# State columns in a tile of their own, and the next stage's first work ahead of the last tile's norm sums

### What does this kernel compute?

```
D_MODEL, SEQ, DEC_SEQ, D_FF = 1024, 2048, 16, 2816

def rmsnorm(x, g):
    y = xf * rsqrt(mean(xf * xf, axis=-1) + EPS); return y * g

def swiglu(h, wg, wu, wd):
    return (silu(h @ wg) * (h @ wu)) @ wd

def even_mixer(h, ...):
    xa, gb, gc, q, k, v, fl = split(h @ w_in)
    ca, new_sconv = causal_dwconv(gc * xa, sconv_ctx, conv_w)   # new_sconv: the last 2 columns
    ya = gb * ca
    c = cumsum(log_sigmoid(fl + b_f))
    yb = softmax(q k^T * HD_B**-0.5 + c_q - c_k, causal) v      # 8 heads x 64
    y = concat([ya, yb]) @ w_out

def odd_mixer(h, ...):
    u, vv, ga, gb = split(h @ w_in)
    u = gelu(u); vv = layernorm(gelu(vv))
    yc = u * spatial_gate(vv, ws, bs)
    yd = silu(layernorm(causal_dwconv(ga * sigmoid(gb), ctx, dw) + dw_b))
    y = concat([yc, yd]) @ w_out
```

### Which lines change?

Three things are changed. First, the convolution's last columns are copied into a small tile `sst`, and the state goes to memory from there; the attention's ACT and DVE programs no longer wait for the state or the forget rows to be out (DVE does before its first normalised output), the ones that the value buffers need are written by GpSimd (POOL) instead of DVE, and the forget rows are computed some units earlier and asked for from memory ahead of the last state and of most of the weights queued behind them. Second, at five stage ends (FFN 0, even mixer, FFN 1, FFN 2, odd mixer) each engine does the first work of the next stage ahead of the fifth tile's norm: one convolution unit, two gate/up tiles, or four units of the odd mixer's `u` projection. Third, the odd mixer's first six `u` units use six PSUM banks in place of two, in a new order of units. The diff, cut:

```diff
-U_JOBS = [("u", cc, t) for cc in range(4) for t in range(5)]
-UV_ORDER = U_JOBS[:5]
+U_JOBS = [("u", cc, t) for cc, t in ((0, 0), (0, 1), (0, 2), (1, 0), (1, 1), (1, 2), (0, 3), (1, 3), (0, 4), (1, 4))]
+U_JOBS += [("u", cc, t) for cc in (2, 3) for t in range(5)]
+U_BANK = [2, 3, 0, 1, 4, 5] + [2 + n % 2 for n in range(6, 20)]
+UV_ORDER = U_JOBS[:6]
...
+EARLY = 2
...
+        sst = arena[:, ARENA_W - 528:ARENA_W - 512]
...
+        vone_words = [arena[:, off_v + 1632 * k:off_v + 1632 * (k + 1)].rearrange("p (j n) -> p j n", j=17)[:, :, 32:64] for k in range(3)]
...
-            def tail(k, tile_fn):
+            def tail(k, tile_fn, next_stage=None):
                 for t in range(5):
                     tile_fn(t)
                     if t >= 1:
                         norm_tile(k, t - 1)
+                if next_stage is not None:
+                    next_stage()
                 norm_tile(k, 4)
 
+            def gu(i, gi, fl, t):
+                f = GROUPS[gi][0] + fl
+                w = wA(("wgu", i, f))
+                if t == 0:
+                    pe.wait_ge(*of("load", "wgu", i, f))
+                b = count["gu"] % 2
+                count["gu"] += 1
+                take(b, ("sg", i, f, t))
+                proj(b, w[:, 0], t, xn, [0, 2, 3, 5][i] if f == 0 else None).then_inc(*sig(f"ps{b}", "gate", i, f, t))
+                if f == i == 0 and t < 4:
+                    norm_tile(0, t + 1)
+                take(2 + b, ("h", i, f, t))
+                proj(2 + b, w[:, 1], t, xn).then_inc(*sig(f"ps{2 + b}", "up", i, f, t))
+
+            def ffn_first(i):
+                for kind, gi, fl, t in ffn_steps(i)[:EARLY]:
+                    gu(i, gi, fl, t)
...
-                        tail([1, 3, 4, 6][i], tile_fn)
+                        tail([1, 3, 4, 6][i], tile_fn, [lambda: conv_tile(0, 0), lambda: ffn_first(2), odd_first, None][i])
...
-                tail(2, tile_fn)
+                tail(2, tile_fn, lambda: ffn_first(1))
+
+            def conv_tile(cc, t):
+                b = (5 * cc + t) % 2
+                w3 = []
+                for m in range(3):
+                    flat = 3 * cc + m
+                    if t == 0:
+                        pe.wait_ge(*of("load", "ewa", flat // 2))
+                    w3.append(wA(("ewa", flat // 2))[:, flat % 2])
+                take(b, ("xa", cc, t))
+                proj(b, w3[0], t, xn, 1 if cc == 0 else None).then_inc(*sig(f"ps{b}", "pxa", cc, t))
+                take(2 + b, ("u", cc, t))
+                proj(2 + b, w3[1], t, xn).then_inc(*sig(f"ps{2 + b}", "pgc", cc, t))
+                take(4 + b, ("ya", cc, t))
+                proj(4 + b, w3[2], t, xn).then_inc(*sig(f"ps{4 + b}", "pgb", cc, t))
...
-                        if (cc, t) == (1, 3):
+                        if (cc, t) != (0, 0):
+                            conv_tile(cc, t)
+                        if (cc, t) == (1, 2):
                             forget_sums()
-                        if (cc, t) == (3, 1):
+                        if (cc, t) == (2, 4):
                             forget_rows()
...
+                        if h == 0 and s == 0:
+                            pe.wait_ge(*of("vone", 2))
...
+            def odd_u(i, t):
+                if t == 0 and i % 2 == 0:
+                    pe.wait_ge(*of("load", "owa", i // 2))
+                b = U_BANK[U_JOBS.index(("u", i, t))]
+                take(b, ("uT", i, t))
+                proj(b, wA(("owa", i // 2))[:, i % 2], t, xn, 4 if i == 0 else None).then_inc(*sig(f"ps{b}", "pu", i, t))
+
+            def odd_first():
+                for _, i, t in UV_ORDER[:4]:
+                    odd_u(i, t)
...
+                ffn_first(3)
                 norm_tile(5, 4)
...
+            def tail(k, x_ready, next_stage=None, first=0):
+                for t in range(first, 4):
+                    norm_tile(k, t, x_ready)
+                norm_squares(k, 4, x_ready)
+                if next_stage is not None:
+                    next_stage()
+                norm_rstd(k, 4)
+
+            def ffn_first(i):
+                ffn_silus(i, 0, EARLY)
...
-                        elif (cc, t) in ((2, 1), (2, 3), (3, 0)):
-                            k = [(2, 1), (2, 3), (3, 0)].index((cc, t))
+                        elif (cc, t) in ((1, 4), (2, 1), (2, 3)):
+                            k = [(1, 4), (2, 1), (2, 3)].index((cc, t))
...
-                for k in range(3):
-                    act.wait_ge(*of("cp out", k))
-                act.wait_ge(*of("scs out", 3))
-                act.wait_ge(*of("scp out", 3))
...
+            def norm_ends(k, final=False, next_stage=None):
+                if k == 1:
+                    forget_start()
+                for c in range(DC):
+                    norm_part(k, 3, c, final)
+                if next_stage is not None:
+                    next_stage()
+                for c in range(DC):
+                    if (k, c) == (1, 4):
+                        conv_u(0, 1)
+                        conv_finish(0, 0)
+                    norm_part(k, 4, c, final)
...
+                            dve.wait_ge(*of("u", cc, 4))
+                            dve.tensor_copy(out=sst[:, 4 * cc:4 * cc + 2], in_=ub[:, SEQ:SEQ + 2]).then_inc(*sig("lfd", "sst", cc, 0))
+                            dve.tensor_copy(out=sst[:, 4 * cc + 2:4 * cc + 4], in_=ub[:, 2 + SEQ + NS:4 + SEQ + NS]).then_inc(
+                                *sig("lfd", "sst", cc, 1))
...
-                    if cc >= 2:
-                        dve.wait_ge(*of("scp out", cc - 2))
-                        dve.wait_ge(*of("scs out", cc - 2))
...
             def even_attn():
-                for k in range(3):
-                    dve.wait_ge(*of("cp out", k))
-                dve.wait_ge(*of("scs out", 3))
-                dve.wait_ge(*of("scp out", 3))
-                for k in range(3):
-                    dve.memset(Vb[k][:, :, 64:128], 1.0).then_inc(*sig("vone", "vone", k))
...
+                    if h == 0 and Q == 0:
+                        for k in range(3):
+                            dve.wait_ge(*of("cp out", k))
...
-                for t in (3, 4):
-                    for c in range(DC):
-                        norm_part(5, t, c)
+                norm_ends(5, False, lambda: ffn_first(3))
...
-            load(n_aug, n_even)
+            load(n_aug, n_aug + 2)
+            pool.wait_ge(*of("acc", 3, 4, 2))
+            for k in range(3):
+                pool.memset(vone_words[k], ONES).then_inc(*sig("vones", "vone", k))
+                pool.wait_ge(*of("vone", k))
+            for h in range(2):
+                pool.wait_ge(*of("c in", h))
+                pool.wait_ge(*of("cs in", h))
+            load(n_aug + 2, n_even)
...
-                    sp.wait_ge(*of("scs out", cc - 2))
...
-                ub = uC[cc % 2]
                 rs = slice(cc * 128, (cc + 1) * 128)
-                sp.wait_ge(*of("u", cc, 4))
-                sp.dma_start(out=scp_o[rs, :], in_=ub[:, SEQ:SEQ + 2]).then_inc(*dsig(f"scp_out{cc % 2}", "scp out", cc))
-                sp.dma_start(out=scs_o[rs, :], in_=ub[:, 2 + SEQ + NS:4 + SEQ + NS]).then_inc(
+                sp.wait_ge(*of("sst", cc, 1))
+                sp.dma_start(out=scp_o[rs, :], in_=sst[:, 4 * cc:4 * cc + 2]).then_inc(*dsig(f"scp_out{cc % 2}", "scp out", cc))
+                sp.dma_start(out=scs_o[rs, :], in_=sst[:, 4 * cc + 2:4 * cc + 4]).then_inc(
...
-            state_out(3)
+
+            def forget_in(h):
+                if h >= NQ:
+                    sp.wait_ge(*of("s", h - NQ, NSTEP - 1))
+                sp.dma_start(out=Ka[h % NQ][64:67, 0:SEQ], in_=cpc[0, :, 16 * h:16 * h + 16, :].rearrange("k j t -> k (j t)")).then_inc(
+                    *dsig(f"c_in{h % 4}", "c in", h))
+                sp.dma_start(out=Ka[h % NQ][64:67, SEQ:NT], in_=cps[h]).then_inc(*dsig(f"cs_in{h % 4}", "cs in", h))
...
+            forget_in(0)
+            forget_in(1)
+            state_out(3)
```

More of the change, by code:

```diff
@@ L847, in even_attn @@
                 even_out()
+            def odd_u(i, t):
[7 more added lines that the diff above has]
+                    odd_u(i, t)
             def odd_v():
-                n = 0
-                for kind, i, t in UV_ORDER:
+                for kind, i, t in UV_ORDER[4:]:
                     if kind == "u":
[L853 to L860, removed]
+                        odd_u(i, t)
                     else:
@@ L1077, in ffn @@
                         norm_squares(0, t + 2, x_loaded, range(6))
-                for t in range(5):
-                    norm_tile([1, 3, 4, 6][i], t, lambda c, t: ("res", i, LG, c, t))
+            def ffn(i):
+                ffn_silus(i, EARLY if i > 0 else 0, 5 * NF)
+                tail([1, 3, 4, 6][i], lambda c, t: ("res", i, LG, c, t), [lambda: conv_xa(0, 0), lambda: ffn_first(2), None, None][i])
             def first_tap(cc, t):
@@ L1090, in first_tap, with conv_xa @@
```

(65 more changed lines are left out.)

171 lines of the change are left out of this document (57 added, 114 removed).

### Where does the old version spend its time?

One profiled execution on the slowest core, in us unless ns is written; L12 is line 12 of the kernel. 1 busy time (PEld: TensorE's weight loads), 2 busy tenths in 40 slices (PEclk: granted clock), 3 DMA queues, 4 the chain that ended last, 5 costly groups with the idle time before them and its releaser, 6 DMA issues.

```text
span 2742.6 us, 45958 instructions; the slowest of 8 cores (2728.6 to 2742.6 us)
## 1 busy us (share of the span) xinstructions
PE 2606.1 (95%) x15779; PEld 1450.2 (53%) x15779; DVE 1229.3 (45%) x2261; ACT 760.4 (28%) x1451; POOL 247.7 (9%) x366
## 2 busy tenths in 40 slices
PE   7999999997898889999999999999999889999998
PEld 3555555454454445555555555555545545555554
DVE  4333243656657635233243633324376752424426
ACT  5110102323766653111101411010253351010113
POOL 2320210040000000000000000000001200000000
PEclk9999999998999999999999999999999989999999
DMA  6531323253023301321213032122272572131113
GB/s 156 90 68 32 72 35 68 47 63 67 21 47 56 76 32 24 58 39 31 43 25 54 13 54 47 24 51 36 68 195 61 134 143 51 24 62 32 27 32 124
DMA packets 120827, 163.29 MB, mean 60 GB/s; under 512 B 50624, under 2 KB 91488, under 8 KB 120096
## 3 DMA queue, kind: packets, MB, share of 16 engines
q0 software_dynamic: 49728, 90.14, 21.0%
q1 hardware_dynamic: 69728, 68.50, 8.8%
q10 hardware_dynamic: 1152, 1.70, 0.2%
HBM read 209.19 MB, written 39.52 MB: 91 GB/s over the span
## 4 chain that ended last, share of the span: by engine, by line
PE 87%; DMA 4%; DVE 3%; issue 3%; ACT 2%; SPq 1%; POOL 1%; ACTq 0%; DVEq 0%; POOLq 0%
PE ps L593 87%; DVE arena L1541 1%; DMA xT<-x_kept 1%; DVE arena L1335 1%; DMA yd_phases<-arena 1%; SPq L2150 1%; DMA scs<-arena 1%; DMA xT<-xT_in 0%; ACT arena L1161 0%; DMA vv<-arena 0%; POOL arena L1848 0%; DMA xT<-arena 0%; ACT arena L1174 0%; DMA yT<-arena 0%; ACT arena L1055 0%
## 5 line engine op out<-in xcount | busy, mean ns | idle before, releaser
L593 PE MATMUL ps<-arena,poolA 128*128 128x416 bf16 (+1 forms) x8480 | 1521.2, 340 | 34.0 <-ACT xT L1141 14.7
L593 PEld LDWEIGHTS ps<-arena,poolA 128*128 128x128 bf16 x8480 | 831.7, 98 | 697.7 <-issue 60.1
L593 PE MATMUL ps<-arena,poolB 128*128 128x416 bf16 (+2 forms) x4128 | 719.9, 333 | 8.7 <-ACT arena L1279 7.0
L1370 DVE TENSOR_TENSOR arena<-ps,arena 128x416 bf16<-128x416 f32 (+1 forms) x440 | 258.5, 588 | 945.1 <-PE ps L593 945.1
L1073 ACT ACTIVATE arena<-ps 128x416 bf16<-128x416 f32 (+1 forms) x440 | 226.4, 515 | 1416.8 <-PE ps L593 1415.2
L593 PEld LDWEIGHTS ps<-arena,poolB 128*128 128x128 bf16 x4128 | 395.2, 98 | 319.5 <-issue 17.3
L1359 DVE SCALAR_TENSOR_TENSOR xT<-ps,xT 128x416 f32<-128x416 f32 (+1 forms) x640 | 375.5, 587 | 206.4 <-PE ps L593 206.2
L593 PE MATMUL ps<-xT 128*128 128x128 bf16 (+4 forms) x848 | 196.9, 309 | 27.8 <-DVE arena L1541 10.0
L1541 DVE TENSOR_REDUCE arena<-ps 128x1 f32<-128x512 f32 (+2 forms) x320 | 174.0, 601 | 52.2 <-PE ps L593 50.6
L1880 POOL DMA_DIRECT2D poolA<-wgu x88 | 48.2, 549 | 1594.9 <-PE ps L593 1548.7
L1335 DVE SCALAR_TENSOR_TENSOR arena<-xT,pv_sb,arena 128x416 bf16<-128x416 f32 (+3 forms) x280 | 172.3, 648 | 41.2 <-ACT arena L1057 39.1
(11 more groups left out here) (152 smaller groups left out, 833.1 us busy)
## 6 DMA issues: line engine op xcount, KB each, us to landing
poolA<-wgu POOLq DMA_DIRECT2D x88, 512.0 KB, 5.2
poolB<-wd POOLq DMA_DIRECT2D x88, 256.0 KB, 8.0
xT<-xT_in SPq DMA_DIRECT2D x32, 208.0 KB, 13.8
yT<-arena SPq DMA_DIRECT2D x32, 208.0 KB, 2.0
toeplitz<-arena SPq DMA_DIRECT2D x32, 160.0 KB, 6.3
poolA<-ewa POOLq DMA_DIRECT2D x10, 512.0 KB, 8.8
xT<-toeplitz SPq DMA_DIRECT2D x4, 1280.0 KB, 18.3
x_kept<-xT SPq DMA_DIRECT2D x4, 1248.0 KB, 5.5
```

What stands on the lines that cost most here:

```text
L593: return pe.matmul(out, lhsT=lhsT, rhs=rhs, start=start, stop=stop, skip_group_check=True)
L1370: dve.tensor_tensor(out=hT[gi % 2][:, fl, t0:t0 + m], in0=PS[2 + b][:, :m], in1=sg[b][:, :m], op=ALU.mult).then_inc(*sig("h", "h", i, f, t))
```

### What were the times without the change?

| | before |
|---|---|
| time, median of 3 (us) | 2745.95 (2742.86 to 3064.14) |
| profiled execution (us) | 2744.17 |
| its span on the slowest core (us) | 2742.6 |
| spans of the eight cores (us) | 2728.6 to 2742.6 |
| granted TensorE clock, cores' means | 0.980 to 0.983 |
| PE busy | 2606.1 us, 95% |
| DVE busy | 1229.3 us, 45% |
| ACT busy | 760.4 us, 28% |
| POOL busy | 247.7 us, 9% |
| share of PE in the chain that ended last | 87% |

### What was expected?

TensorE, busy for 95% of the span, bounds the kernel. Gains of 21.5, 14 and 1.4 us, gross 37, less 4 us, take 2744 to 2711 us profiled, 2712 for the median, range 2699 to 2730.

### Did it help?

Run time went down by 1.1%.

| | before | after |
|---|---|---|
| median (us) | 2747.53 (4 runs) | 2716.56 (4 runs) |
| ratio to before | | 0.9887, 95% interval 0.9862 to 0.9912 |
| span of the profiled execution, slowest core (us) | 2742.6 | 2710.1 |
| spans of the eight cores (us) | 2728.6 to 2742.6 | 2704.3 to 2710.1 |
| granted TensorE clock, cores' means | 0.980 to 0.983 | 0.985 to 0.988 |

The change makes the kernel 31.0 us faster (2747.53 x 0.0113), a real gain that is smaller than 2%. One execution of each kernel came out near 3000 us with one die at a lower clock; it counts in the medians and not in the ratio.

What follows compares the result with a forecast made beforehand.

Steps and rivals of the forecast that it cites:

- 4 us of new waits: Whole kernel: 4 us taken off the gain for two more ACT table loads, late key rows and weights, and DVE's fuller order.
- The stage ends: Five stage ends: TensorE's wait for the first square, slow sums and slow matmuls go, 4.3 us each, 21.5 us.
- small remainder: Matmuls behind the fifth tile's sums at a stage end: slow for a moment, some 0.5 us more to win.
- extra table loads: FFN starts: two more ACT table loads of 1.28 us, mostly hidden.
- The fifth end: Odd mixer's end: counted like the other four stage ends, 4.3 us to win.
- The attention's start: Attention's start: TensorE's gap of 14.68 us goes, 14 us, and 1.4 us for the eight matmuls behind it.
- nothing there waits any more for a transfer that started late: Attention's start: with the state in its own tile, no wait for a late transfer remains; 14 us counted.
- The other side: Next stages and attention's start: late fifth tile makes TensorE wait over 8 us inside each stage, weights come late; 2755 us.

### Why was the prediction right?

**What it said.** The kernel would go from 2746 to 2712 us (2699 to 2730), since PE bounds it and stands still in few places: 4.3 us at each of five stage ends, 15.4 us at the attention's start, less 4 us of new waits. It took 2716.56 us, 31.0 us less than before (ratio 0.9887, interval 0.9862 to 0.9912). Direction, size and range hold.

**The main cause.** TensorE (PE) no longer stands still while ScalarE (ACT) squares the fifth tile at four stage ends, nor at the attention's start until the small state transfers have landed. Of the 31 us about 20 come from the next stage's work ahead of the fifth tile's squares and about 10 from the attention's start. With the early work alone taken out again, the kernel kept 10.5 us of its gain (ratio 0.9962, interval 0.9949 to 0.9974). With the wait for the state transfers alone put back it kept 22.0 us (ratio 0.9920, interval 0.9903 to 0.9936). These two kernels were measured in another series than the 31 us, and by the intervals the split is good to some 5 to 8 us.

**The stage ends: 21.5 us predicted, about 17 measured, with one of five terms missed.** The term for one end was the wait of 1.88 us for the first square, 1.91 us because the fifth tile's eight sums ran at the squares' pace, and 0.5 us of slow matmuls. The trace after shows all three gone at four ends: eight sums in 1.52 us, no wait, and a granted clock of 1.00 over the 12 us where the mean was 0.86. What I had put down as a small remainder is the clock: at FFN 0's end PE had the full clock up to 505.4 us, through the gap and into the sums that the squares pace, and then 1.2 GHz up to 508.8 us. At the even mixer's end the clock stayed full on three of the eight cores of the kernel before; the step from there took 471.7 us on these, and 472.0 to 473.2 us where it fell, so the clock cost 0.3 to 1.5 us. Two FFN starts, between which only the order at the stage end differs, got shorter by 3.9 and 4.0 us (472.5 to 468.6, 472.6 to 468.6). That is a bit less than 4.3; PE now has two waits, of 0.22 and 0.17 us, for pieces of the fifth normalised tile and of the product, which come late. With the early work alone taken out, the four ends got longer by 4.7, 3.4, 4.5 and 4 to 5 us. The chain that ended last in the kernel after, at the start of FFN 1 (start, us, what):

```profile
1051.49 1.28 ACT L1069
1054.57 1.23 DVE arena L1354 x3
...
1057.30 1.17 DVE arena L1354 x2
...
1059.12 2.92 PE ps L598 x16
```

The 1.28 us are a table load for the logarithm, which ACT has to do again since two Silu came in between; behind it stand the pieces of the normalised tile, which VectorE (DVE) writes, and then PE. So one of the extra table loads at this start, which the prediction called mostly hidden, lies on the chain; in PE's waits no more than 0.4 us of it is seen.

**The fifth end.** The prediction counted the odd mixer's end like the others, 4.3 us. It gave nothing: with and without the early work the step from that end to FFN 3's end is 476 us (475.8 without it, 475.2 to 476.3 in the kernels measured beside it that have it). The 2.6 us by which this step is shorter in the kernel after than in the kernel before (479.4 to 476.8) are then hardly its doing. PE's timeline there, in the kernel after:

```profile
2217.04 1.57 PE L598 MATMUL ps<-arena,ones_b 128*128 128x416 bf16 x8
2222.48 8.47 PE L598 MATMUL ps<-arena,poolA 128*128 128x416 bf16 x32 [3.87 <-DVE xT L1808]
2230.79 1.52 PE L598 MATMUL ps<-arena,ones_b 128*128 128x400 bf16 x8
```

The early work needs PSUM banks that still hold the mixer's last results, and DVE frees them only when the kept part of the residual is back from memory, a transfer of 25.5 us that starts late in the chain. PE waits 3.87 us for the banks, and then does the 32 matmuls in 8.47 us, mostly at the lower clock (1.2 GHz from 2221.1 to 2228.0 us), where 32 took 5.79 us at the end of the even mixer. Before, the wait of 1.88 us for the first square stood there too, but right behind a wait of DVE of 4.35 us for that transfer, which the diff leaves as it is and which the prediction did not look for. That the total came out all the same is in part luck: the attention is 4.6 us longer in the kernel without the early work (442.7 against 438.1 us), so the early work gained there, for a reason that isn't shown, about what the fifth end lacked.

**The attention's start: 15.4 us predicted.** The gap of 14.68 us on the slowest core is gone, with the slow matmuls behind it (eight in 1.57 us now). On the other cores of the kernel before the gap was 7.3 to 19.8 us, and on the two with the shortest (7.3 and 8.5) PE then waited 10.1 and 4.2 us more for the forget rows. The step from FFN 0's end to the first score matmul shrank by 24.1 us in the median core, and with the early work out it still shrank by 17.8 (123.4 to 105.6, measured in another series). But the step behind it grew from 432.5 to 438.3 us, 5.8 us. So the prediction's sentence that nothing there waits any more for a transfer that started late failed: ACT waits 4.34 and 6.31 us, and DVE 4.64 and 6.44 us, for stores of values and keys. The prediction took off 4 us in all for late key rows, late weights and DVE's order; the size was about right and the reason wrong. It was not the weights alone: with four weight loads held back by over 20 us more the step stayed at 438.1 us. What costs the time is the small transfers again: with the last two state transfers (128 pieces of 8 bytes each) alone asked for much later, the step fell to 433.3 us. The change took away that the engines wait for the state; it left the state ahead of the attention's first stores of keys and values, with only two staging buffers each, and so about 5 us of the gain went again, in waits for those stores.

**What of the state's transfer.** The prediction said that the state no longer stands in the way, and not why its transfer took 14.9 us. It is not only the weight loads ahead of it. With the wait put back and the state asked for 3.6 us before any weights, its second transfer landed after 4 to 14 us, median 9.7; with the weights ahead, after 12 to 20 us, median 17.7. Asked for 100 us later, where the cores are some microseconds apart and no weights are loaded, the two transfers took 2.9 to 9.3 us. The page "DMA: Bandwidth & Descriptors" of the Trainium skill, in its section on the anatomy of one DMA, puts the fixed cost of a transfer issued by GpSimd at about 2 us, most of it the receipt of the write. The stores here are issued by SyncE; undisturbed, those of 128 and 208 KB took 1.7 and 1.9 to 2.0 us in all, near that figure, and these transfers of 1 KB took more. The same page, in its specifications, states that below 512 bytes a DMA engine reads, modifies and writes; no run here shows whether that is the reason.

**The other side.** That the fifth tile comes so late that PE waits over 8 us in each next stage (2755 us) did not happen: PE's waits for normalised pieces are 3.9 us in the whole kernel, and 3.3 of these lie in its first 100 us.

**A gap that nobody had priced.** Two of eight cores of the kernel before, the slowest among them, had one more gap of PE, 4.21 and 3.32 us in the first convolution units, with no releaser in the profile. None of the other 62 core profiles of this study (eight kernels, eight cores) has a gap of that kind over 1.1 us. It makes that core's steps look 4 us worse (its span is 2742.6 us, and 2741.7 on the slowest core without such a gap), and is the reason why medians over the cores are compared here. Its cause is open.

### What carries over to other kernels?

At a stage end, put work of the next stage that needs neither the last tile nor a bank that is still held ahead of the last tile's reduction; the gain is the wait and, where the clock fell, the slow matmuls behind it, and here a bank that waited for a transfer cancelled it. When a wait for a small transfer is taken away, look at what stands behind that transfer on the same queue: the wait may come back there, and moving the transfer itself is the second half of the change. Where work of another stage makes ACT switch its table (1.28 us here), check on the chain whether the switch lies ahead of a result that is wanted.

### What did the runs show of the hardware?

A store of 1 KB in 128 pieces of 8 bytes took 7.3 to 18.9 us to land at the attention's start (eight cores, kernel before, with weight loads under way), while the key stores of 208 KB in rows of 1.6 KB that were asked for from 625 to 650 us took 1.9 to 2.3 us on all cores. With no weight load near, and the cores no longer at the same point, it took 2.9 to 9.3 us. And such a transfer slows what comes behind it on its queue: with it and the weights both out of the way the key stores asked for before 612 us landed in 2.0 to 3.4 us (medians of the eight cores), with the weights alone out of the way in 7.8 to 11.5. Loads on another queue are slowed as well: the first weight load of 512 KB behind the state, issued by GpSimd, took 9.5 to 14.0 us to land in the kernel after, and 5.9 to 7.4 us with the state alone asked for later. The Trainium skill's page "DMA: Bandwidth & Descriptors" states, in its section on back-pressure in remote DMA, for transfers between cores that stalled writes also stall the other queues of the DMA engine that they come from. The traces here show a slowing of stores to memory and of loads, and whether it comes about this way isn't shown.

The granted clock fell to half behind gaps of PE of 1.9 us that were followed by eight sums at the pace of the squares (3.3 to 3.5 us at four ends, 4.6 at the odd mixer's). On the slowest core of the kernel before it did so at all five stage ends (mean 0.86 over 12 us at four, 0.77 at the fifth), on the eight cores in 34 of 40 cases. At the four ends where the gap was filled it stayed at 1.00 on all eight cores.
